# Modulation with output columns on the partitions, and a first layer that starts eighth by eighth in plain float32

**Trace summary.** One profiled execution on the slowest core, in us unless ns is written; L12 is line 12 of the kernel. 1 busy time (PEld: TensorE's weight loads), 2 busy tenths in 40 slices (PEclk: granted clock), 3 DMA queues, 4 the chain that ended last, 5 costly groups with the idle time before them and its releaser, 6 DMA issues.

```text
span 1694.0 us, 20780 instructions
## 1 busy us (share of the span) xinstructions
PE 1617.1 (95%) x7964; PEld 1348.9 (80%) x7965; DVE 1288.0 (76%) x1200; ACT 944.6 (56%) x924; POOL 97.3 (6%) x105
## 2 busy tenths in 40 slices
PE   3999999899999999998999999999999999999997
PEld 3878887688878888877887888888888888878885
DVE  7998685878668756856987989888898888854454
ACT  2354554434343455544776777777676777743433
POOL 1007020000000050200000000000000000000000
PEclk9999999999999999998999999999999999999999
DMA  8986434888328644346997989899898998955510
GB/s 328 368 345 247 149 103 193 354 319 306 141 101 328 257 149 149 117 194 240 356 374 281 375 321 367 333 352 380 311 373 320 369 346 338 378 205 195 180 69 26
DMA packets 64750, 450.47 MB, mean 266 GB/s; under 512 B 9106, under 2 KB 9106, under 8 KB 10516
## 3 DMA queue, kind: packets, MB, share of 16 engines
q1 hardware_dynamic: 63956, 449.27, 69.4%
q0 software_dynamic: 704, 0.05, 0.0%
HBM read 448.24 MB, written 1.05 MB: 265 GB/s over the span
## 4 chain that ended last, share of the span: by engine, by line
PE 89%; DVE 6%; ACT 2%; issue 1%; DMA 1%; SPq 0%; POOL 0%; DVEq 0%; ACTq 0%; POOLq 0%
PE ps L864 26%; PE ps L866 25%; PE ps L865 25%; DVE w_lo L1383 2%; PE ps L981 2%; PE ps L1118 1%; PE ps L1120 1%; PE ps L1121 1%; ACT w_hi L574 1%; PE ps L1292 1%; PE ps L907 1%; DMA X<-in_x_dram 1%; PE ps L1150 1%; DVE nat L1398 1%; PE ps L1303 0%
## 5 line engine op out<-in xcount | busy, mean ns | idle before, releaser
L1383 DVE TENSOR_TENSOR w_lo<-raw_a,w_hi 128x2048 fp32r<-128x2048 f32 x190 | 436.7, 2303 | 142.9 <-ACT w_hi L574 139.1
L1383 DVE TENSOR_TENSOR w_lo<-raw_b,w_hi 128x2048 fp32r<-128x2048 f32 x185 | 423.3, 2291 | 82.7 <-ACT w_hi L574 79.8
L574 ACT ACTIVATE w_hi<-raw_a 128x2048 fp32r<-128x2048 f32 x190 | 362.5, 1912 | 153.0 <-PE ps L866 87.4
L574 ACT ACTIVATE w_hi<-raw_b 128x2048 fp32r<-128x2048 f32 x185 | 354.0, 1914 | 57.6 <-PE ps L866 57.6
L864 PE MATMUL ps<-w_hi,xt_hi 128*128 128x512 f32 (+1 forms) x864 | 342.5, 396 | 7.4 <-DVE xt_lo L1421 5.8
L866 PE MATMUL ps<-w_hi,xt_lo 128*128 128x512 f32 (+1 forms) x864 | 335.0, 388 | 0.0
L865 PE MATMUL ps<-w_lo,xt_hi 128*128 128x512 f32 (+1 forms) x864 | 334.8, 388 | 0.0
L864 PE MATMUL ps<-w_hi,xg_hi 128*128 128x512 f32 x632 | 255.5, 404 | 4.5 <-DVE xg_lo L1806 4.5
L866 PE MATMUL ps<-w_hi,xg_lo 128*128 128x512 f32 x632 | 248.6, 393 | 1.9 <-issue 1.9
L865 PE MATMUL ps<-w_lo,xg_hi 128*128 128x512 f32 x632 | 247.2, 391 | 0.0
L864 PEld LDWEIGHTS ps<-w_hi,xt_hi 128*128 128x128 f32 x864 | 164.0, 190 | 40.9 <-DVE xt_lo L1421 6.3
(11 more groups left out here) (232 smaller groups left out, 1674.2 us busy)
## 6 DMA issues: line engine op xcount, KB each, us to landing
raw_b<-in_experts_dram SPq DMA_DIRECT2D x168, 1024.0 KB, 4.9
raw_a<-in_stream_dram SPq DMA_DIRECT2D x128, 1024.0 KB, 4.9
raw_a<-in_experts_dram SPq DMA_DIRECT2D x98, 1024.0 KB, 4.8
raw_b<-in_stream_dram SPq DMA_DIRECT2D x29, 1024.0 KB, 5.3
table<-in_mix_table_dram SPq DMA_DIRECT2D x2, 576.0 KB, 5.7
X<-in_x_dram SPq DMA_DIRECT2D x1, 1024.0 KB, 11.1
G<-in_post_mix_dram SPq DMA_DIRECT2D x2, 512.0 KB, 5.7
G<-in_post_ffn_dram SPq DMA_DIRECT2D x2, 512.0 KB, 6.9
```

The lines of the kernel that those rows point to most:

```text
L574: act.activation(w_hi[:, at % SPLIT_SLOTS, :], raw(j), ACT.Copy).then_inc(hi_done, 1)
L1383: dve.tensor_tensor(w_lo[:, a, :], raw(j), w_hi[:, a, :].bitcast(F32), ALU.subtract).then_inc(lo_done, 1)
```

**Starting point.**

| | before |
|---|---|
| time, median of 3 runs | 1693.01 us |
| the profiled execution: time, span | 1695.74 us, 1694.0 us |
| TensorE matmul (PE) busy | 1617.1 us, 95% |
| VectorE (DVE) busy | 1288.0 us, 76% |
| ScalarE (ACT) busy | 944.6 us, 56% |
| GpSimd (POOL) busy | 97.3 us, 6% |
| read from HBM | 448.24 MB, 265 GB/s over the span |
| the chain that ended last | PE 89%, DVE 6%, ACT 2%, issue 1%, DMA 1% |

**Computes.**

```python
c_act = jax.nn.silu(c)
for layer in range(2):
    mod = c_act @ w_ada[layer] + b_ada[layer]
    sh1, sc1, g1, sh2, sc2, g2 = jnp.split(mod[:, None, :], 6, axis=-1)
    h = rms_norm(x, norm_pre_mix[layer]) * (1.0 + sc1) + sh1
    y = token_mixer(h, w_in[layer], ...)        # proj = h @ w_in, 7424 columns; q and k first
    x = x + g1 * rms_norm(y, norm_post_mix[layer])
    h = rms_norm(x, norm_pre_ffn[layer]) * (1.0 + sc2) + sh2
    y = swiglu(h, ...) if layer == 0 else moe_swiglu(h, ...)   # 8 experts, top 2
    x = x + g2 * rms_norm(y, norm_post_ffn[layer])
return x
```

**Modification.** A modulation slab now has the output columns on the partitions and the 1024 inputs along the free dimension. VectorE multiplies it by `silu(c)`, which lies as a row on all partitions (`c_row`), and the same instruction sums the row into one element of `ada_sum`. A shift or scale so lands where it is used. A gate, which is needed along the free dimension, is spread by GpSimd as diagonal blocks, and TensorE multiplies these by ones (`spread_gate`). The bias is loaded in rows and turned once for all. The order of modulation slabs is new: 12 of them lie under layer 0's mixer (before 16), 20 under the dense feed-forward (before 16), 8 under layer 1's mixer (as before), 8 at the start (as before).

Layer 0's start is new as well. Its six query and key slabs go unsplit into `start_w` (which shares its place with the buffers `w_hi` and `w_lo`). The normed x is turned ahead of the modulation, and each eighth of it (128 of the 1024 channels) is modulated and multiplied as soon as its own slab of modulation is through, in 24 rounds of four plain float32 matmuls, 128 x 128 by 128 x 256.

```diff
-CHUNKS = [(0, 0), (0, 1), (0, 2), (0, 5), (0, 3), (0, 4), (1, 0), (1, 1), (1, 3), (1, 4), (1, 2), (1, 5)]
+START = 6
+START_ROUNDS = [(k, g) for k, g in ((0, 0), (1, 0), (0, 1), (1, 1), (2, 0), (2, 1), (0, 2), (3, 0), (3, 1), (1, 2), (2, 2), (3, 2))]
+START_ROUNDS += [(k + 4, g) for k, g in (...the same twelve...)]
...
+        if l == 0:
+            for h in range(2):
+                m = first[4 * h:4 * h + 4]
+                g = win[3 * h:3 * h + 3]
+                out += [m[0], g[0], m[1], g[1], m[2], g[2], m[3]]
...
 SyncE
-            sp.dma_start(c_sb[:, :], c_cols).then_inc(in_c, 16)
+            sp.dma_start(c_row[:, :], c_cols.rearrange("p k -> (p k)").partition_broadcast(P)).then_inc(in_c, 16)
+            sp.dma_start(X[:, :, :], x[0].rearrange("(t p) d -> p t d", p=P)).then_inc(in_x, 16)
+            sp.dma_start(perm[:, :, :], perm_table.rearrange("p (a n) -> p a n", a=4)).then_inc(in_small, 16)
...
 ScalarE
+                for i in range(4):
+                    act.wait_ge(tr_psum, i + 1)
+                    act.activation(x_cols[:, 2 * i:2 * i + 2, :]..., ps(i), ACT.Copy).then_inc(x_turned, 1)
...
+                for k in range(KD):
+                    act.wait_ge(x0_ready, k + 1)
+                    act.activation(xt_hi[:, k, :], x_cols[:, k, :], ACT.Copy).then_inc(x0_hi, 1)
 TensorE
-            def mod_sum(m, i, at=None, read=None):
-                if CHUNKS[m][1] % 3 == 2:
-                    for half in range(2):
-                        ins = pe.matmul(ps(6 + half), ones, acc(m)[:, half * 512:(half + 1) * 512], start=True, stop=True)
-                ...
-                for b in range(4):
-                    ins = pe.transpose(at[:, b // 2, b % 2 * P:(b % 2 + 1) * P], acc(m)[:, k * P:(k + 1) * P], ident)
+            def spread_gate(i, half, at):
+                for b in range(4):
+                    ins = pe.matmul(at[:, b // 2, b % 2 * P:(b % 2 + 1) * P], ones, spread(i)[:, 4 * half + b, :], start=True, stop=True)
...
+                for k, g in START_ROUNDS:
+                    m = 3 * (k // 4) + g
+                    pe.wait_ge(x0_ready, k + 1)
+                    pe.wait_ge(start_in[m], 16)
+                    for b in range(4):
+                        o = bank[win_bank(0, g)[0]][:, b // 2, (b % 2) * T:(b % 2 + 1) * T]
+                        c = k % 4 * 512 + b * P
+                        ins = pe.matmul(o, start_slab(m)[:, c:c + P], x_cols[:, k, :], start=(k == 0 and b % 2 == 0),
+                                        stop=(k == KD - 1), skip_group_check=True)
+                    if k % 4 == 3:
+                        ins.then_inc(pe_done, 1)
 VectorE
-                    ins = dve.scalar_tensor_tensor(acc(m), raw(SLOT[n])[:, i * D:(i + 1) * D], c_act[:, k:k + 1], acc(m),
-                                                   ALU.mult, ALU.add)
+            def column(i, n, k):
+                v = raw(SLOT[n])[:, i * D:(i + 1) * D]
+                return dve.scalar_tensor_tensor(v, v, 1.0, c_row[:, :], ALU.mult, ALU.mult, accum_out=ada_sum[:, i, k:k + 1])
...
+                for k in range(KD):      # start of layer 0
+                    dve.wait_ge(slab_in[SLOT[n]], 16 * USE[n])
+                    column(0, n, k)
+                    link(column(1, n, k))
+                    dve.tensor_tensor(shift[:, 0, k:k + 1], shift[:, 0, k:k + 1], ada_sum[:, 0, k:k + 1], ALU.add).then_inc(lo_done, 1)
+                    link(dve.scalar_tensor_tensor(scale[:, 0, k:k + 1], scale[:, 0, k:k + 1], ada_sum[:, 1, k:k + 1],
+                                                  gains[:, 0, k:k + 1], ALU.add, ALU.mult))
+                    dve.wait_ge(x_turned, k // 2 + 1)
+                    dve.tensor_scalar(x_cols[:, k, :], x_cols[:, k, :], scale[:, 0, k:k + 1], shift[:, 0, k:k + 1],
+                                      ALU.mult, ALU.add).then_inc(x0_ready, 1)
+                    if k:
+                        low_columns(k - 1)
```

More of the change, by code:

```diff
@@ L82 @@
 PICK_TURN, PICK_WEIGH = 5, 8
-CHUNKS = [(0, 0), (0, 1), (0, 2), (0, 5), (0, 3), (0, 4), (1, 0), (1, 1), (1, 3), (1, 4), (1, 2), (1, 5)]
[L91 to L104, removed]
+ADA_UNDER_WIN = ([6, 7, 8, 9, 10, 12, 14, 16, 18, 20, 22, 24], [3, 4, 5, 6, 7, 8, 9, 10])
+ADA_UNDER_FFN = [3, 4, 5, 7, 8, 9, 11, 12, 13, 14, 15, 17, 18, 19, 20, 21, 23, 24, 25, 26]
+GATES_AFTER_WIN = ({11: (0, 0), 12: (0, 1)}, {7: (2, 0), 8: (2, 1), 11: (3, 0), 12: (3, 1)})
+GATES_AFTER_FFN = {14: (1, 0), 17: (1, 1)}
+WIN_ORDER = [[(g, h) for h in range(2) for g in range(3)] + [(g, h) for g in range(3, WIN_GROUPS - 1) for h in range(2)],
              [(g, h) for g in (3, 4, 0, 1, 2, *range(5, WIN_GROUPS - 1)) for h in range(2)]]
@@ L109, with win_bank, pre_norm, gate @@
 WIN_TURN = [{g: i for i, g in enumerate(out.values())} for out in WIN_OUT]
[L112 to L117, removed]
-def static_slabs():
-    def ada(m):
-        return [("ada", CHUNKS[m][0], CHUNKS[m][1], q) for q in range(4)]
-    out = ada(0)
+START = 6
+START_ROUNDS = [(k, g) for k, g in ((0, 0), (1, 0), (0, 1), (1, 1), (2, 0), (2, 1), (0, 2), (3, 0), (3, 1), (1, 2), (2, 2), (3, 2))]
+START_ROUNDS += [(k + 4, g) for k, g in ((0, 0), (1, 0), (0, 1), (1, 1), (2, 0), (2, 1), (0, 2), (3, 0), (3, 1), (1, 2), (2, 2), (3, 2))]
+def win_bank(l, turn):
+    if l == 0 and turn < 5:
+        return turn % 3, turn - 3
+    return (turn - 3 * (l == 0)) % 2, turn - 2
+def static_slabs():
+    def pre_norm(l, w):
+        return [("mod", l, w, k) for k in range(KD)]
+    def gate(l, w):
+        return [("gate", l, w, q) for q in range(4)]
+    first = pre_norm(0, 0)
+    out = []
     for l in range(LAYERS):
         win = [("win", l, g, h) for g, h in WIN_ORDER[l]]
-        under = [s for m in ((2, 3, 4, 5), (10, 11))[l] for s in ada(m)]
+        under = gate(0, 0) + pre_norm(0, 1) if l == 0 else gate(1, 0) + gate(1, 1)
+        if l == 0:
[3 more added lines that the diff above has]
+                out += [m[0], g[0], m[1], g[1], m[2], g[2], m[3]]
         for i, slab in enumerate(win):
+            if l == 0 and i < START:
+                continue
             out.append(slab)
-            if l == 0 and i < 2:
-                out += ada(1)[2 * i:2 * i + 2]
-            elif i >= SEAM * l and i and under:
+            if i in ADA_UNDER_WIN[l]:
                 out.append(under.pop(0))
@@ L136, in static_slabs @@
         if l == 0:
-            under = [s for m in (6, 7, 8, 9) for s in ada(m)]
+            under = gate(0, 1) + pre_norm(1, 0) + pre_norm(1, 1)
             for i, (kind, g, h) in enumerate(DENSE_ORDER):
@@ L149 @@
     FIRST.setdefault(_s[:2], _n)
-PRODUCTS = [n for n, s in enumerate(SLABS) if s[0] != "ada"]
+PRODUCTS = [n for n, s in enumerate(SLABS) if s[0] not in ("mod", "gate")]
 NUMBER = {n: m for m, n in enumerate(PRODUCTS)}
@@ L173, in slab_slots @@
     for n in range(N_STATIC):
+        if n in PRODUCTS[:START]:
+            slot.append(None)
+            before.append(None)
+            use.append(None)
+            continue
         wide = f0 <= n <= f1
@@ L220, in chunks @@
         return m[first * P:(first + n) * P, cols].reshape(n, P, -1).transpose(1, 0, 2)
-    if kind == "ada":
-        v = np.concatenate([chunks(w["w_ada"][l], 2 * b, 2, slice(at, at + n)) for at, n in ada_columns(a)], 2)
+    if kind in ("mod", "gate"):
+        at = [(3 * a + i) * D + b * P for i in range(2)] if kind == "mod" else [(3 * a + 2) * D + (2 * b + i) * P for i in range(2)]
+        v = np.stack([w["w_ada"][l][:, c:c + P].reshape(KD, P, P).transpose(2, 1, 0) for c in at], 1)
     elif kind == "win":
@@ L255, in sem @@
             return ctx.enter_context(nc.semaphore(name))
+        in_turn = ExitStack()
+        start_w = sb("start_w", [P, START, SLAB], where=in_turn)
+        in_turn.close()
         w_hi = sb("w_hi", [P, SPLIT_SLOTS, SLAB], F32R)
@@ L263, in hybrid_block_kernel @@
         in_turn = ExitStack()
-        acc0 = sb("acc0", [P, D], where=in_turn)
+        c_row = sb("c_row", [P, D], where=in_turn)
         in_turn.close()
@@ L272, in hybrid_block_kernel @@
         ident, ones, iota, earlier = (perm[:, i, :] for i in range(4))
-        c_sb = sb("c_sb", [P, KD])
-        c_act = sb("c_act", [P, KD])
+        ada_sum = sb("ada_sum", [P, 2, KD])
         gains = sb("gains", [P, LAYERS * 2, KD])
[L276 to L282, removed]
+        mods = sb("mods", [P, LAYERS * 2, 3, KD])
+        shift, scale, post = (mods[:, :, i, :] for i in range(3))
+        stats = sb("stats", [P, 4, TILES])
+        ssum, var, std, rstd = (stats[:, i, :] for i in range(4))
+        router_b = sb("router_b", [P, EXPERTS])
+        router_w = sb("router_w", [P, KD, EXPERTS])
         in_turn = ExitStack()
@@ L442, in _ @@
         def _(sp):
[L443 to L453 removed]
+            sp.dma_start(c_row[:, :], c_cols.rearrange("p k -> (p k)").partition_broadcast(P)).then_inc(in_c, 16)
+            sp.dma_start(X[:, :, :], x[0].rearrange("(t p) d -> p t d", p=P)).then_inc(in_x, 16)
```

(232 more changed lines are left out.)

103 lines of the change are left out of this document (39 added, 64 removed).

**Estimate beforehand.** The prediction took TensorE (95% busy) to bound the kernel wherever it has data; 11 us from the earlier end of the start and 10.5 us of later TensorE work make 21.5 us: 1671 us, range 1660 to 1684 us.

**Outcome.** About level: a run takes 0.3% less time than it did.

The changed kernel takes 1688.68 us, the median of 20 runs from 1685.39 to 1692.57 us; the kernel before takes 1693.49 us in 20 runs beside it. The ratio is 0.997 with a 95% interval of 0.996 to 0.998: a gain of 4.8 us, where 21.5 us was forecast.

A forecast was written before the change was run, and what follows sets the result against it.

The forecast's parts named there:

- the whole distance to the old 75.2 us, 11 us: Layer 0's start: last query/key product ends at 64 us instead of 75.2 us, counted as 11 us gained.
- The start: Layer 0's queries and keys: first eighth ready near 19 us, 96 matmuls need 41 us, end 64 us, 11 us earlier.
- the 4 us set aside for low clock and first waits: Layer 0's start: some 4 us added to 19 + 41 us, giving its end at 64 us.
- The rival named in the prediction: Layer 0's start: waits for eighths keep TensorE at 1.2 GHz, matmuls end near 102 us, kernel about 1709 us; slower 0.04.
- One step of the start: VectorE in layer 0's start: about 4.1 us for each eighth of x, the last ready near 48 us.
- The later saving: TensorE after the start: gates and transposes of 17.5 us give way to 32 matmuls of 7 us, saving 10.5 us.

**Why the prediction was wrong.**

**The main cause.** The change gained 4.8 us and not 21.5 us because TensorE, after finishing the queries and keys, stood still for 12.35 us, until ScalarE had copied a bank of queries out of PSUM. ScalarE had that copy in its queue behind the split of a slab that was not loaded yet (slab 8, where slab 6 is the first product slab after those of the queries and keys). That slab could not be loaded before VectorE had made the low part of slab 6, and VectorE was waiting for a high part of x that ScalarE held behind yet another split, of slab 7. With the three early splits taken out, the kernel took 1673.7 us, 15.0 us less than the changed kernel's 1688.7 us. In the traces the difference is 14.0 us; the pause of 12.35 us and 2.4 us of low clock behind it, less 0.9 us that TensorE then waits once for the low part of a slab, make 13.9 us of it.

**The step that failed.** The prediction let the last float32 round end at 64 us and took the whole distance to the old 75.2 us, 11 us, as gain. It thus put the wait between that round and the next product at nothing, without a reason; it was 12.35 us. The order on ScalarE and the buffer that slab 8 needs were both there to be read in the two kernels. (The two lines that split a slab after each of the last three eighths are not in the shortened diff.) When TensorE gets ahead, what it meets next has to be asked for each engine: which buffer the next product needs, who frees it, and what stands ahead of that in the same queue. In the changed kernel the copy started at 71.37 us, right behind the split that had waited 9.96 us for its load; without the early splits the first bank was copied in 0.60 us at 52.96 us, as soon as TensorE released it. With only the split of slab 8 moved behind the copy, the kernel took 1680.7 us and the next product came 8.8 us earlier. The Trainium skill, page "PSUM — Partial Sum Buffer", section "Engine vs sequencer instructions", says that the queues of ScalarE, VectorE and GpSimd are strictly first in, first out. The trace agrees for ScalarE, with the 9.96 us above.

**The start was right in what sets its pace, and came earlier than forecast.** The forecast had the first eighth of x ready near 19 us, TensorE as the pace at 0.43 us for a matmul, and the end at 64 us. TensorE began at 16.37 us, took 0.434 us for each (39.98 us for 184 records of half a matmul), waited once, 1.31 us, and ended at 59.65 us. Most of the 4 us set aside for low clock and first waits were not needed: the first eight records took 1.98 us, close to the 1.74 us of eight later ones, and the granted clock was 1.00. The start thus ended 15.7 us before the old one, where 11 us was forecast. The rival named in the prediction, that waits for single eighths keep TensorE at 1.2 GHz, did not come about there; the low clock came after the start, in the pause. One step of the start was right by luck. VectorE was given 4.1 us for each eighth and the last one was expected near 48 us; it came at 47.1 us, but by 3.4 us of work for each and waits of up to 1.65 us for the slab of modulation, which the forecast left out.

One plain float32 matmul of 256 columns took 0.434 us, against 0.12 us for a float32r one, 3.6 times. The Trainium skill, page "FP8 and Floating Point Precision", section "TensorE Precision Notes", gives true float32 four passes through the array, and the trace agrees closely. Three float32r products, 0.36 us, are therefore still cheaper for TensorE than one of float32: it had 41.7 us of products to run at the start instead of 34.6 us. What the new start gains is its earlier begin, 16.37 us for 30.81 us; from there to the last query/key product it took 43.3 us, and the old one 44.6 us with its low clock and its wait for the second chunk.

**The later saving was mis-sized.** It was put at 10.5 us, with 0.22 us for each of the 48 transposes that go. The row of 0.44 us that this rested on holds four records, and they were read as two transposes with two records each. That a float32 transpose has two records, like a plain float32 matmul, is not so: the trace before has 64 for eight chunks of eight, one for each. The chain before and the chain after put a half of a chunk beside a half of a gate:

```profile
374.74 0.45 PE ps L961 x4
```

```profile
108.44 0.89 PE ps L974 x8
```

Four transposes take 0.45 us, the four float32 matmuls of the same size 0.89 us. The removed work is 4 x 1.72 + 48 x 0.11 = 12.2 us, the added 8 x 0.89 = 7.1 us, and the saving 5.1 us. In the kernel without the pause, the stretch from the last query/key product to the end was 1612.0 us against 1618.6 us before, 6.6 us less. Not all of that is products: in the dense feed-forward TensorE's waits for the normed input went from 3.3 to 1.0 us, and no run shows why. The Trainium skill, page "TensorE: Matmul & The Clock Gate", section "Terms", says that on trn2 matmul and weight load gained a transpose mode, 4x faster for float32. Here a transpose was twice as fast as the plain float32 matmul of that size, 0.11 for 0.22 us, and the measurement decides.

**What the profiled pair adds up to.** 15.7 us from the start and 6.6 us later, less 14.1 us that the changed kernel takes longer than the kernel without the pause from the last round to the end, are 8.2 us, the difference of the spans. The timed medians show 4.8 us; the profiled execution before was 2.3 us above its median.

**The errors nearly met.** Without the pause the kernel stands at 1673.7 us, near the forecast 1671 us, but through a start 4.7 us better than forecast and a later saving 3.9 us smaller by the traces, 5.4 us by the sum of rows. That is luck: a total that comes out is no evidence for its terms.

**What to carry to other kernels.**

When a stage is made to end sooner, follow the next instruction of the bounding engine back through every buffer that it needs, and look at what stands ahead of each releaser in its own queue. A prefetch (a split, a copy ahead) that may wait for a load belongs behind whatever the bounding engine is about to need. Here three splits made ahead of time cost 15 us, and with them gone TensorE waited 0.9 us in their place.

**What the runs showed of the hardware that was not expected.**

One load of 512 KB, the gain row at L481, held SyncE for 9.84 us at its issue (38.40 to 48.24 us) without a semaphore wait in the program, while DMA moved some 415 GB/s; the loads behind it, slab 7 among them, were issued only then. The same issue took 0.52 us in the kernel before. With the 1.7 MB of tables moved behind, slab 7 was split 5.0 us sooner. In the kernel without the early splits the issue still took 9.73 us, and TensorE had no pause: the hold lengthened the chain, and the order on ScalarE let it reach TensorE. Which limit held the issue up was not tried.

A multiplication with a sum along the row costs VectorE no more than the multiply-add did: two of 128 x 1024 start 1.14 us apart (13.13 and 14.27 us) with the 0.08 us for reading the accumulator among them, where four multiply-adds took 5.24 us, 1.31 us each.
